# Hybrid decoder layer on eight cores: gates copied out by ScalarE, B's projection units placed anew, opening loads split by part

## The edit

Three parts. ScalarE copies the gate's bank to SBUF (`UO`) and takes the exponential from there, and VectorE multiplies with that copy; for mixer B it reads the attention output straight from its PSUM bank, and ScalarE's copy of that bank is gone; a bank is not held back for a gate any more. B's units stand at other steps: BK two steps later, BKT behind both further BQ units, BV and BQ earlier, O units and the sample's B pieces moved by a step or two. At the start x tile 0 comes in two halves, wA[0] as K, V, Q and gate, the later x tiles wait for units, and the small sample tensor comes later.

```diff
@@ -193,12 +193,12 @@
             add_set(_tile_groups(T, 1), kind="B", j=i, T=T, H=T // 4)
             gates.append((len(steps) - 1, ("BG", i, T, 0)))
         if T < 7:
-            for at, u in ((0, ("RBQ", 0, T + 1, 0)), (0, ("BK", 0, T + 1, 0)), (1, ("BV", 0, T + 1, 0)), (2, ("BKT", 0, T + 1, 0)),
-                          (2, ("BQ", 0, T + 1, 0)), (3, ("BQ", 1, T + 1, 0)), (4, ("BQ", 2, T + 1, 0))):
+            for at, u in ((0, ("RBQ", 0, T + 1, 0)), (0, ("BV", 0, T + 1, 0)), (1, ("BQ", 0, T + 1, 0)), (2, ("BK", 0, T + 1, 0)),
+                          (2, ("BQ", 1, T + 1, 0)), (3, ("BQ", 2, T + 1, 0)), (4, ("BKT", 0, T + 1, 0))):
                 fill.setdefault(base + at, []).append(u)
             piece(base + 5, "qrot", T + 1)
         if T:
-            for n, at in enumerate((2, 3, 4, 4, 5, 6, 6, 7)):
+            for n, at in enumerate((3, 4, 4, 5, 5, 6, 6, 7)):
                 fill.setdefault(base + at, []).append(("O", 0, T - 1, n))
...
     for x in range(4):
-        unit(b0 + 3 + x, "SHB", x, 0, 0)
-    piece(b0 + 2, "constB")
-    piece(b0 + 8, "rope", "B")
-    piece(b0 + 9, "pn", "B")
-    piece(b0 + 10, "new", "B")
-    unit(b0 + 11, "SNB", 0, 0, 0)
-    item = [b0 + 10 + n for n in range(16)]
+        unit(b0 + (0, 1, 2, 4)[x], "SHB", x, 0, 0)
+    piece(b0 + 1, "constB")
+    piece(b0 + 6, "rope", "B")
+    piece(b0 + 7, "pn", "B")
+    piece(b0 + 8, "new", "B")
+    unit(b0 + 9, "SNB", 0, 0, 0)
+    item = [b0 + 8 + n * 5 // 4 for n in range(16)]
...
-    ubank, before, hold, busy = {}, {}, [-2, -2], [None, None]
+    ubank, before, busy = {}, {}, [None, None]
     turn = 0
     for i, u in [(-1, u) for u in LEAD] + [(i, u) for i in range(NV) for u in units(i)]:
-        free = [b for b in (turn, 1 - turn) if hold[b] < i]
-        b = free[0]
-        ubank[u], before[u] = b, busy[b]
-        busy[b], turn = u, 1 - b
-        if u[0] in ("G", "BG"):
-            hold[b] = i
+        ubank[u], before[u] = turn, busy[turn]
+        busy[turn], turn = u, 1 - turn
...
-            if w[0] in ("G", "BG"):
-                e.wait_ge(m_f.sem, m_f.at[(gated(w), "u")])
-            elif w[0] in ("K", "BK"):
...
+                if (kind, T, kc) == ("RQ", 0, 4):
+                    e.wait_ge(m_x0b.sem, 16)
...
+        elif prev and prev["kind"] == "B":
+            e.wait_ge(m_f.sem, m_f.at[(k, "u")])
...
             k = gated(u)
+            uo = UO[fnum[k] % 2]
+            if fnum[k] >= 2:
+                e.wait_ge(m_mix.sem, fnum[k] - 1)
+            e.copy(out=uo[:, :], in_=bank[:, :]).then_inc(m_ea.sem, 1)
             if fnum[k]:
                 e.wait_ge(m_f.sem, m_f.at[(SETS[fnum[k] - 1], "m")])
-            e.activation(out=eG[:, :], in_=bank[:, :], func=AF.Exp, scale=-1.0).then_inc(m_ea.sem, 1)
+            e.wait_ge(m_ea.sem, m_ea.at[u])
+            e.activation(out=eG[:, :], in_=uo[:, :], func=AF.Exp, scale=-1.0).then_inc(m_ea.sem, 1)
...
-                e.copy(out=UO[f % 2][:, :], in_=bankO[:, :]).then_inc(m_ao.sem, 1)
...
-        if st["kind"] != "B":
-            e.wait_ge(m_pv.sem, m_pv.at[i])
+        e.wait_ge(m_pv.sem, m_pv.at[i])
         if st["kind"] == "A":
             a = slice((st["T"] % 4) * 512, (st["T"] % 4 + 1) * 512)
             if st["T"] % 4 == 0:
                 e.wait_ge(m_ao.sem, m_ao.at[(("d16", st["j"], 3, st["H"]), "d")])
-            e.tensor_tensor(out=uo[:, :], in0=bankO[:, :], in1=accO[:, a], op=ALU.add).then_inc(m_f.sem, 1)
+            e.tensor_tensor(out=accO[:, a], in0=bankO[:, :], in1=accO[:, a], op=ALU.add).then_inc(m_f.sem, 1)
             e.tensor_tensor(out=md[:, :], in0=bankD[:, :], in1=accD[:, a], op=ALU.add).then_inc(m_f.sem, 1)
-            g = ("G", st["j"], st["T"], 0)
+            e.wait_ge(m_ea.sem, m_ea.at[(("G", st["j"], st["T"], 0), "e")])
             e.wait_ge(m_f.sem, at[(k, "uo")])
+            e.tensor_tensor(out=uo[:, :], in0=accO[:, a], in1=uo[:, :], op=ALU.mult).then_inc(m_f.sem, 1)
+            e.wait_ge(m_f.sem, at[(k, "ud")])
         elif st["kind"] == "F16":
             r = st["r"]
             if r == 0:
                 e.wait_ge(m_ao.sem, m_ao.at[(("acc", 0, 3, 0), "d")])
-            for o, bank, acc, name in ((uo, bankO, accO, "uo"), (md, bankD, accD, "ud")):
-                e.tensor_tensor(out=o[:, :].rearrange("p (t m q) -> p t m q", t=4, q=4), in0=bank[:, :].rearrange("p (q t m) -> p t m q", q=4, t=4),
-                                in1=acc.rearrange("p (t r x) -> p r t x", t=4, r=4)[:, r].rearrange("p t (m q) -> p t m q", q=4),
-                                op=ALU.add).then_inc(m_f.sem, 1)
-            g = ("G", 0, r, 1)
+            accOr, accDr = [acc.rearrange("p (t r x) -> p r t x", t=4, r=4)[:, r] for acc in (accO, accD)]
+            for o, bank, acc in ((accOr.rearrange("p t (m q) -> p t m q", q=4), bankO, accOr),
+                                 (md[:, :].rearrange("p (t m q) -> p t m q", t=4, q=4), bankD, accDr)):
+                e.tensor_tensor(out=o, in0=bank[:, :].rearrange("p (q t m) -> p t m q", q=4, t=4),
+                                in1=acc.rearrange("p t (m q) -> p t m q", q=4), op=ALU.add).then_inc(m_f.sem, 1)
+            e.wait_ge(m_ea.sem, m_ea.at[(("G", 0, r, 1), "e")])
             e.wait_ge(m_f.sem, at[(k, "uo")])
+            uo3 = uo[:, :].rearrange("p (t x) -> p t x", t=4)
+            e.tensor_tensor(out=uo3, in0=accOr, in1=uo3, op=ALU.mult).then_inc(m_f.sem, 1)
+            e.wait_ge(m_f.sem, at[(k, "ud")])
         else:
-            g = ("BG", st["j"], st["T"], 0)
-            e.wait_ge(m_ao.sem, m_ao.at[k])
-        e.wait_ge(m_ea.sem, m_ea.at[g])
-        e.tensor_tensor(out=uo[:, :], in0=bankU[ubank[g]][:, :], in1=uo[:, :], op=ALU.mult).then_inc(m_f.sem, 1)
-        if st["kind"] == "B":
+            e.wait_ge(m_ea.sem, m_ea.at[(("BG", st["j"], st["T"], 0), "e")])
+            e.tensor_tensor(out=uo[:, :], in0=bankO[:, :], in1=uo[:, :], op=ALU.mult).then_inc(m_f.sem, 1)
             e.wait_ge(m_ao.sem, m_ao.at[(k, "d")])
-        else:
-            e.wait_ge(m_f.sem, at[(k, "ud")])
         e.scalar_tensor_tensor(out=md[:, :], in0=eG[:, :], scalar=1.0, in1=md[:, :], op0=ALU.add, op1=ALU.mult).then_inc(m_f.sem, 1)
...
     def pool_main(e):
-        e.dma_start(out=xsT, in_=d_xsT.rearrange("p (k n) -> p k n", k=8)).then_inc(m_xs.sem, 16)
         e.dma_start(out=wR, in_=d_wR.rearrange("p (k f) -> p k f", k=8)).then_inc(m_wR.sem, 16)
         for t in range(8):
-            if t >= 4:
-                e.wait_ge(m_un.sem, m_un.at[("RQ", 0, t - 3, 0)])
-            e.dma_start(out=xT[:, t], in_=d_xT[t].rearrange("p (k f) -> p k f", k=8)).then_inc(m_xT[t].sem, 16)
+            if t == 2:
+                e.wait_ge(m_un.sem, m_un.at[("V", 0, 0, 0)])
+            elif t == 3:
+                e.wait_ge(m_un.sem, m_un.at[("Q", 0, 1, 0)])
+            elif t >= 4:
+                e.wait_ge(m_un.sem, m_un.at[("RQ", 0, t - 2, 0)])
             if t == 0:
-                e.dma_start(out=wA[0], in_=d_wA[0].rearrange("p (k f) -> p k f", k=8)).then_inc(m_wA[0].sem, 16)
+                e.dma_start(out=xT[:, t, 0:4], in_=d_xT[t][:, 0:2048].rearrange("p (k f) -> p k f", k=4)).then_inc(m_xT[t].sem, 16)
+                e.dma_start(out=xT[:, t, 4:8], in_=d_xT[t][:, 2048:4096].rearrange("p (k f) -> p k f", k=4)).then_inc(m_x0b.sem, 16)
+            else:
+                e.dma_start(out=xT[:, t], in_=d_xT[t].rearrange("p (k f) -> p k f", k=8)).then_inc(m_xT[t].sem, 16)
+            if t < 2:
+                for part in ((1, 2, 0), (3,))[t]:
+                    e.dma_start(out=wA[0][:, part], in_=d_wA[0][:, part * 1024:(part + 1) * 1024].rearrange("p (k f) -> p k f", k=8)).then_inc(m_w0[part].sem, 16)
+            if t == 0:
                 e.dma_start(out=eye, in_=dc["eye"][:, :]).then_inc(m_eye.sem, 16)
-            if t == 2:
+            if t == 1:
+                e.dma_start(out=xsT, in_=d_xsT.rearrange("p (k n) -> p k n", k=8)).then_inc(m_xs.sem, 16)
                 e.dma_start(out=maskT, in_=dc["maskT"][:, :]).then_inc(m_masks.sem, 16)
                 e.dma_start(out=maskD, in_=dc["maskD"][:, :]).then_inc(m_masks.sem, 16)
         e.wait_ge(m_un.sem, m_un.at[("RQ", 0, 5, 0)])
-        e.dma_start(out=wA[1], in_=d_wA[1].rearrange("p (k f) -> p k f", k=8)).then_inc(m_wA[1].sem, 16)
+        e.dma_start(out=wA[1].rearrange("p a k f -> p (a k f)"), in_=d_wA[1]).then_inc(m_wA[1].sem, 16)
...
     def sp_main(e):
         e.dma_start(out=esink[:], in_=d_sinkp[:, :]).then_inc(m_const.sem, 16)
-        for t in range(2):
-            e.dma_start(out=cs[t][:, :], in_=dc["CS"][:, t * 512:(t + 1) * 512]).then_inc(m_cs[t].sem, 16)
+        e.dma_start(out=cs[0][:, :], in_=dc["CS"][:, 0:512]).then_inc(m_cs[0].sem, 16)
         for n in range(2):
             e.dma_start(out=ktab[n].rearrange("p x r f -> p (x r f)"), in_=dc["ktab"][KU[n][2]]).then_inc(m_kt[n].sem, 16)
+        e.wait_ge(m_xT[0].sem, 16)
```

(44 more changed lines are left out.)

## What the kernel has to compute

```python
DILATED_CONFIGS = ((128, 1), (512, 4), (2048, 16))
def _project(x, pos, w_in):
    h = jnp.einsum('bsd,de->bse', x, w_in)
    qa, ka, va, ga, qb, kb, vb, gb = jnp.split(h, SPLIT_IDX, axis=-1)
    ...   # rotary on the first quarter of each head of q and k
def _prompt_layer(x, w_in, sinks, w_o, ln_g, ln_b):
    ...
    for _, d in DILATED_CONFIGS:
        m, den, o = _band_partial(_dilate(qa[:, :, :, None], d), _dilate(ka, d), _dilate(va, d))
        parts.append((_undilate(m, b, s, d), _undilate(den, b, s, d), _undilate(o, b, s, d)))
    oa = _merge(parts)
    ...
    ob = _merge([(_undilate(m, b, s, 1), _undilate(den, b, s, 1), _undilate(o, b, s, 1))], sink)
    y = _output(x, oa, ob, ga, gb, w_o, ln_g, ln_b)
def _output(x, oa, ob, ga, gb, w_o, ln_g, ln_b):
    mix = jnp.concatenate([oa.reshape(b, s, A_W).astype(x.dtype) * jax.nn.silu(ga),
                           ob.reshape(b, s, B_W).astype(x.dtype) * jax.nn.silu(gb)], axis=-1)
    out = jnp.einsum('bse,ed->bsd', mix, w_o)
    return _layer_norm(ALPHA * x + out, ln_g, ln_b)
```

## Where the time went without the edit

| | before |
|---|---|
| median of 3 runs | 1083.06 us (1082.3 to 1088.04) |
| the profiled execution | 1091.87 us, its slowest core's span 1090.2 us |
| spans of the eight cores | 1059.3 to 1090.2 us |
| granted TensorE clock, cores | 0.888 to 0.908 |
| PE busy | 852.4 us (78%) |
| DVE busy | 652.2 us (60%) |
| ACT busy | 569.6 us (52%) |
| POOL busy | 50.8 us (5%) |

### Its profile

The page is one execution under the profiler, slowest core; times in us unless marked ns, Lnnn a source line. Parts: engine busy times, 40 slices in busy tenths (PEclk is TensorE's granted clock), DMA queues, the critical chain, the costliest instruction groups (busy, mean ns, idle before and its releaser), DMA issues.

```text
span 1090.2 us, 24781 instructions; the slowest of 8 cores (1059.3 to 1090.2 us)
## 1 busy us (share of the span) xinstructions
PE 852.4 (78%) x8788; PEld 493.5 (45%) x8788; DVE 652.2 (60%) x1314; ACT 569.6 (52%) x902; POOL 50.8 (5%) x78
## 2 busy tenths in 40 slices
PE   2487779858788797688787976898897976879765
PEld 1354546536456456464464543444443534344322
DVE  1145465755766666667464563466746767676786
ACT  0144257535556464575666555466655444546562
POOL 2000000210001010010000000000000000000000
PEclk9889989869889799898797799999998888879898
DMA  9967541766684976673440317124322555432333
GB/s 146 169 136 144 113 95 43 113 100 124 142 112 79 140 104 150 114 110 91 98 123 10 75 29 188 46 75 127 101 97 78 154 139 127 106 80 103 119 113 141
DMA packets 132211, 118.64 MB, mean 109 GB/s; under 512 B 60556, under 2 KB 113564, under 8 KB 130172
## 3 DMA queue, kind: packets, MB, share of 16 engines
q1 hardware_dynamic: 101468, 92.19, 31.7%
q0 software_dynamic: 30624, 24.88, 18.0%
HBM read 107.35 MB, written 33.64 MB: 129 GB/s over the span
## 4 chain that ended last, share of the span: by engine, by line
PE 47%; DVE 15%; DMA 14%; issue 11%; ACT 9%; SPq 3%; DVEq 1%; ACTq 0%; POOL 0%; POOLq 0%
PE ps_u L843 18%; PE ps_u L855 8%; PE ps_u L850 7%; PE ps_o L915 5%; PE scores L879 4%; PE ps_d L931 3%; ACT arena L1043 3%; DMA arena<-arena 2%; DVE arena L1358 2%; DMA pkva<-arena 2%; DMA t_q<-arena 2%; DMA arena<-wA 2%; DMA arena<-ca 2%; DMA t_v<-arena 2%; DVE arena L1398 1%
## 5 line engine op out<-in xcount | busy, mean ns | idle before, releaser
L843 PE MATMUL ps_u<-xT_sb,arena 128*128 128x512 bf16 x1024 | 275.3, 418 | 57.3 <-DMA xT_sb<-xT 16.6
L1043 ACT ACTIVATE arena<-scores 128x1024 bf16<-128x1024 f32 (+1 forms) x236 | 239.5, 1018 | 92.1 <-PE scores L879 91.3
L1358 DVE TENSOR_TENSOR arena<-arena 128x1024 bf16<-128x1024 bf16 (+1 forms) x236 | 161.0, 683 | 174.3 <-ACT arena L1043 172.2
L855 PE MATMUL ps_u<-arena,xT_sb 128*128 128x128 bf16 x2560 | 173.0, 231 | 47.8 <-DVE arena L1184 29.9
L855 PEld LDWEIGHTS ps_u<-arena,xT_sb 128*128 128x128 bf16 x2560 | 160.9, 104 | 61.2 <-issue 57.7
L843 PEld LDWEIGHTS ps_u<-xT_sb,arena 128*128 128x128 bf16 x1024 | 99.8, 105 | 188.8 <-issue 109.8
L915 PE MATMUL ps_o<-arena 128*64 128x128 bf16 (+1 forms) x1616 | 104.4, 247 | 49.1 <-DVE arena L1358 28.2
L850 PE MATMUL ps_u<-arena 128*128 128x512 bf16 x512 | 124.1, 394 | 22.3 <-DVE arena L1418 10.5
L879 PE MATMUL scores<-arena 64*128 64x128 bf16 (+1 forms) x1616 | 112.6, 258 | 18.3 <-DMA arena<-arena 10.3
L1036 ACT ACTIVATE arena<-ps_u 128x512 f32<-128x512 f32 x64 | 38.3, 598 | 152.7 <-PE ps_u L843 152.4
L915 PEld LDWEIGHTS ps_o<-arena 128*64 128x64 bf16 x1616 | 57.9, 115 | 118.0 <-issue 112.7
(11 more groups left out here) (147 smaller groups left out, 745.1 us busy)
## 6 DMA issues: line engine op xcount, KB each, us to landing
arena<-ca SPq DMA_DIRECT2D x48, 256.0 KB, 7.2
arena<-x SPq DMA_DIRECT2D x21, 512.0 KB, 5.4
y<-arena SPq DMA_DIRECT2D x21, 512.0 KB, 3.0
xT_sb<-xT POOLq DMA_DIRECT2D x8, 1024.0 KB, 16.5
pkva<-arena SPq DMA_DIRECT2D x32, 256.0 KB, 3.9
arena<-t_v SPq DMA_DIRECT2D x15, 512.0 KB, 5.6
arena<-ca POOLq DMA_DIRECT2D x48, 128.0 KB, 8.3
xT_sb<-x SPq DMA_DIRECT2D x11, 512.0 KB, 4.8
```

The lines of the kernel that those rows point to most:

```text
L843: mm = e.matmul(bank[:, :], lhsT=w[:, kc, c:c + 128], rhs=rhs, start=(kc == 0), stop=(kc == 7))
L855: mm = e.matmul(bank[:, r * 128:(r + 1) * 128], lhsT=xT[:, T, kc, r * 128:(r + 1) * 128], rhs=w[:, kc, c:c + 128], start=(kc == 0), stop=( ...
L1043: e.activation(out=pT[i % 2][:, :, lo:], in_=scores[i % 2][:, :, lo:], func=AF.Exp, scale=0.125).then_inc(m_ex.sem, 1)
L1358: e.tensor_tensor(out=p, in0=p, in1=m, op=ALU.mult).then_inc(m_mk.sem, 1)
```

## Timing with the edit

Change in run time: +1.2%.

The changed kernel takes 1094.76 us, median of 4 runs (1091.71 to 1095.85), against 1082.68 us before. The ratio is 1.0117, with a 95% interval of 1.0085 to 1.0149: slower by 1.2%, where 1060 us was forecast. The profiled execution took 1095.85 us; its slowest core's span is 1094.3 us.

The account below looks back on a forecast made before the run. Bounds taken: loads at the start and TensorE's waits for VectorE in the last third. 8 + 12 + 3 = 23 us off 1083 gave 1060 us, 8 times in 10 between 1044 and 1077.

Parts of the forecast that it names:

- The start: Opening loads: first K needs 1.5 MB instead of 2.6, x tiles no longer crowd row copies; 8 us off.
- B's stage: Mixer B, seven of eight tiles: nearly all of 21.4 us of TensorE waits before K's transposes should go; 12 us counted.
- The forecast's other reading: B stage: each stall leaves following work at the low clock; eight matmuls of line 843 took 2.95 us, otherwise 1.83.
- The gate: Gate's bank freed by a ScalarE copy instead of VectorE's multiply, whose waits are 7.2 us; 3 us off.
- The strongest other side: Copies delay A's exponentials (19 us), B's output bank waits for VectorE, start gives nothing: about 1090 us; slower 0.05.

## Review

### Why the prediction was wrong

**The start: 8 us forecast.** The forecast was that the first K would need 1.5 MB instead of 2.6, and that the row copies would no longer be crowded by x tiles. (The loads issued up to the first K's weights are 1024 + 1024 + 256 + 32 KB before, some 2.3 MB, and 1.5 MB after.) Up to the first attention step both came true, and more than 8 us: the first K projection starts at 18.0 us instead of 23.3, TensorE's wait for the row copies ahead of the first scores falls from 10.3 to 0.5 us, and the first attention exponential starts at 40.9 us instead of 53.4, 12.5 us earlier (all means of the cores). The step that failed is that this lead would last. By step 20 (of 236 attention steps, each counted from the start of ScalarE's exponential) it is 160.3 - 157.7 = 2.6 us. Over the ten kernels traced here, step 20 comes at 155.1 to 161.6 us with the split loads and at 160.3 to 162.1 us with the old ones, so that even these 2.6 us lie within the spread.

Steps 2 to 20 took 111.8 us instead of 100.3. TensorE's idle time there rose by 5.9 us (21.9 to 27.8). Of this 4.7 us are waits for row copies, which in the kernel before all lay ahead of the first step; one V store, issued at 41.81 us between the x tile loads of 40.73 and 44.09 us, took 19.48 us to land, and row loads stand behind it. The rest is busy time: TensorE ran at the low clock, 1.2 GHz by the granted clock in the trace, for 26.4 instead of 17.5 us (means of the cores). The waits for x tiles themselves are no part of this, they end before step 2. The waits of the changed kernel's TensorE in its first 80 us (us in total, times, longest):

```profile
PE ps_u L849 <- DMA xT_sb<-xT: 17.9, 4, 12.2
PE ps_u L861 <- DVE arena L1195: 7.3, 4, 2.5
PE scores L885 <- DMA arena<-arena: 6.6, 1, 6.6
```

In the changed kernel line 849 is the Q, gate and rotary projections, line 861 K and V, line 856 the output units.

The granted clock by stretch, before and then after, from 60 to 80 us (stretch, us, busy of PE, PEld, DVE, ACT and POOL, PEclk, DMA share, GB/s):

```profile
60.00:80.00 20.00, 15.83 (x202) 11.45 (x201) 9.90 (x24) 9.03 (x14) 0.53 (x1) 0.91 0.80 140
```

```profile
60.00:80.00 20.00, 16.55 (x184) 10.35 (x184) 7.28 (x16) 9.47 (x15) 0.53 (x1) 0.75 0.56 128
```

TensorE was busier and did fewer matmuls, 184 against 202 (not the same ones, as the changed kernel is some steps ahead), at a mean granted clock of 0.75 against 0.91, so more of the stretch ran at 1.2 instead of 2.4 GHz. With the old loads put back into the changed kernel the ratio to before was 1.0188 (1.0137 to 1.0239) against 1.0117 (1.0085 to 1.0149), so the split start is no cause of the loss.

**B's stage: 12 us forecast, and here lies the loss.** The forecast read "TensorE line 855 waits for VectorE line 1184, 21.4 us in 7 waits" as K's transposes waiting for K's rotary, and concluded that moving the transposes away would remove it. That step is wrong. Line 855 is the K and V projections; the transposes are line 800. Line 1184 is only the first of K's operations behind the rotary unit's. The chain of waits of the kernel before, in such a place (start us, us, what):

```profile
692.93 0.06 DVE arena L1161
...
693.54 0.23 DVE arena L1184
693.76 0.00 issue
693.77 1.95 PE ps_u L855 x32
```

The unit with 32 matmuls of line 855 is the V projection at step 1. The two PSUM banks go to the units in turn, so here it takes the bank of the unit two before it, the rotary unit, and waits until VectorE's five operations there (lines 1149 to 1161) are done: the last of them, 0.69 us long, ends 0.15 us before the projection goes on. The name in the row is that of the operation that stood nearest in time. After the change another unit stands in this place, B's first query projection (BQ) or in one tile a unit of the sample, and it waits no less: 24.7 us in 7 waits from 640 to 1040 us, 19.7 and 5.0 us. The Trainium skill, page "Perfetto Trace Analysis", section "Identifying Dependency Chains", advises looking at the semaphores that an instruction waits on; here the kernel's table `before[u]`, the unit that had the bank last, gives the true releaser, and the rows after the change, which name the rotary unit's own last operation (VectorE line 1172), agree with it.

The new order adds a second wait. In the order before, the rotary unit and K's projection stand in neighbouring banks; VectorE works off both in one go, and by the time TensorE has stood once, for the rotary unit's bank, K's bank is nearly free as well. In the new order K's projection stands two steps later, and VectorE reaches its four short operations only behind whatever it has in hand. The kernel with only the new order of projections shows it (chain of waits, slowest core):

```profile
852.67 1.29 DVE arena L1456
...
854.05 0.06 DVE arena L1458
...
855.25 0.69 DVE arena L1369
855.94 0.14 DVE arena L1195
856.07 0.13 DVE arena L1196
856.21 0.13 DVE arena L1197
856.34 0.14 DVE arena L1198
856.48 0.14 issue
856.61 1.89 PE ps_u L856 x8
```

Two passes of a layer norm (lines 1456 and 1458) and a mask (line 1369) stand ahead of half a microsecond of rotary work, and an output unit, which takes K's bank in that kernel, waits 2.2 us here and up to 3.6 us elsewhere. In the changed kernel it is mostly the last BQ that takes K's bank; such waits are 8.7 us there from 640 to 1040 us, and the kernel before has none in that stretch. The Trainium skill, page "PSUM — Partial Sum Buffer", section "Engine vs sequencer instructions", states that VectorE's queue is strictly first in, first out; the trace agrees, the four operations come only after the 1.28 us passes ahead of them.

The main cause of the measured outcome is this order of B's projections, with K's projection apart from the rotary unit; it is shown by exchange. With all of the placement undone and gate copy and split start kept, the ratio to before was 1.0006 (0.9971 to 1.0041), so the placement carries the whole loss of 1.2%. With only the new order of projections on the old placement of all else, the ratio to before was 1.0126 (1.0076 to 1.0176). With K's projection put back next to the rotary unit, which sets V's and the first Q's a step later, and the late transposes kept, it was 0.9961 (0.9930 to 0.9992). The waits for these two banks were 29.4 us in the first and 19.8 us in the second; the wait for the rotary unit's bank was 19.2 and 19.8 us, so the difference lies in the wait for K's bank. The forecast's other reading, that eight matmuls behind such a wait run at the low clock (2.95 against 1.83 us), was right, but with the waits still there it had nothing to give back. No run puts K's projection alone back into the changed kernel itself, where the output units and the sample's work have moved too.

For the two other moves within the placement no change of the whole time is shown: with the sample's work put back the ratio was 1.0101 (1.0067 to 1.0134), with the output units put back 1.0061 (1.0014 to 1.0107), both overlapping the changed kernel's interval. The profiles show that the sample's new steps shift time: with them tiles 4 to 7 take 211.3 us instead of 221.0, and what follows the last step 47.9 us instead of 43.7. In the changed kernel the last part holds a wait for rows of x whose load is issued behind a store (chain of waits of the slowest core):

```profile
1047.48 4.59 DMA xT_sb<-x
...
1053.09 3.46 PE ps_u L849 x8
```

There VectorE waits 3.0 to 3.7 us for these rows on every core. With the output units at their old steps it is 0.8 to 1.4 us, and yet the end stays at 47.6 us; what makes the end longer is thus left open, beyond that it goes with the sample's new steps.

**The gate: 3 us forecast.** That the bank comes free earlier is right: the 7.2 us for VectorE's multiply are gone. The 3 us left out that B's output bank, which a ScalarE copy had emptied, now waits for that same multiply, 8.3 us in the same stretch. ScalarE's busy time rose by 17.6 us, near the 19 us forecast; its share of the chain that ended last rose from 9% to 12%, so not all of it is off the path. On the kernel before, the gate's copy alone gave a ratio of 1.0012 (0.9965 to 1.0059); in the changed kernel, with the old gate put back, it was 1.0074 against 1.0117, intervals overlapping. No gain and no loss is shown.

**The strongest other side** was given as 1090 us and came close by its time, not by its mechanism: it named ScalarE's extra copies as the main cost, and with them kept and the placement undone the loss was gone. The part on B's output bank waiting for VectorE was true.

### What to carry to other kernels

Before a wait is "removed" by moving the unit in the row, find out which unit waits and for which buffer: with two banks in turn, the unit two before it is what it waits for, and whichever unit is put in that place inherits the wait. Units whose banks a busy, in-order engine has to free belong next to each other, so that their two waits are one; spread out, each waits anew for whatever that engine has in hand. An earlier start is worth only what is left of it later: here 2.6 of 12.5 us twenty steps on.

### What the runs showed of the hardware

I had not expected how much of the start's lead the clock would take. In steps 2 to 20 of the changed kernel TensorE was at the low clock for 8.9 us more than before (26.4 against 17.5 us, mean of the cores); at half the speed this costs an estimated 4.5 us, beside the 5.9 us that it stood idle longer. Up to step 20 as a whole the time at the low clock was nearly the same, 32.1 us before and 28.9 us after: ahead of step 2 it fell from 14.6 to 2.5 us, so it had moved from the opening into the steps.

Longer waits went with more low clock in B's stage too, but loosely. In steps 180 to 235, mean of the cores, the kernel with K's projection two steps behind the rotary unit stood idle 70.4 us and was at the low clock for 63.2 us; with K's projection put back it was 61.1 and 52.6 us, with all of the placement undone 61.4 and 58.4 us. So the idle time is what the order sets, and some 6 us of low clock come and go at the same idle time.
